# The middle-sum subtraction of the chunked recurrence, on POOL instead of VectorE

## The diff under test

The subtraction of steps 2 to 27 moves from VectorE's stream into POOL's (`level_offset`); VectorE keeps those of steps 0 and 1. POOL's loop over units is opened for the recurrence: `recurrence_units` alternates one or two subtractions with one weight split. POOL's subtraction waits until ScalarE has read the buffer two steps before (`e_ready`); VectorE's waited for its own product (`z_ready`).

```diff
--- before.py
+++ after.py
@@ -539,9 +539,33 @@
                 pool.tensor_tensor(h_lo[:, m, :], normed(m), h_hi[:, m, :].bitcast(F32), ALU.subtract)\
                     .then_inc(S("h_ready_pool"), 1)
 
+        def level_offset(step):
+
+            if step >= LV * CHUNKS:
+                return
+            c, n = step // LV, step % LV
+            half = LEVELS[n]
+            pool.wait_ge(S("e_ready"), 2 * step - 2)
+            b = B[:, :, c * P:(c + 1) * P].rearrange("p h (b t) -> p h b t", t=2 * half)
+            pool.tensor_tensor(g_e[:, step % 2, :].rearrange("p (h b t) -> p h b t", h=GH, t=2 * half), b,
+                               b[:, :, :, half:half + 1].broadcast_to([P, GH, P // (2 * half), 2 * half]),
+                               ALU.subtract).then_inc(S("offset_ready"), 1)
+
+        def recurrence_units():
+
+            pool.wait_ge(S("sums_copied"), ALL_CHUNKS)
+            for c in range(CHUNKS):
+                u = FIRST["branch"] + 4 * (c + 1)
+                for n in range(LV):
+                    level_offset(LV * c + n + 2)
+                    if n % 2 == 0 and (c < CHUNKS - 1 or n == 0):
+                        split(u + n // 2 + 1, (u + n // 2 + 1) % 4, 16 * ((u + n // 2 + 1) // 4 + 1))
+
         for u in range(4):
             split(u, u, 16)
-        stream(4, FIRST["up"] + 2)
+        stream(4, FIRST["branch"] + 5)
+        recurrence_units()
+        stream(FIRST["out_s"] + 2, FIRST["up"] + 2)
         residual_odd()
         low_odd()
         stream(FIRST["up"] + 2, UNITS)
@@ -1909,12 +1933,8 @@
             return t.rearrange("p (h b s t) -> p h b s t", h=GH, s=2, t=LEVELS[n])
 
         def offset(step):
-            if step >= LV * CHUNKS:
-                return
             c, n = step // LV, step % LV
             half = LEVELS[n]
-            if step >= 2:
-                dve.wait_ge(S("z_ready"), 2 * step - 2)
             b = B[:, :, c * P:(c + 1) * P].rearrange("p h (b t) -> p h b t", t=2 * half)
             vec.tensor_tensor(g_e[:, step % 2, :].rearrange("p (h b t) -> p h b t", h=GH, t=2 * half), b,
                               b[:, :, :, half:half + 1].broadcast_to([P, GH, P // (2 * half), 2 * half]),
@@ -2024,7 +2044,6 @@
                 step = LV * c + n
                 if step:
                     decayed(step)
-                offset(step + 2)
                 if step >= 1:
                     take(step - 1)
                 if n == 0:
```

## The program it belongs to

```python
def gla_chunked(q, k, v, g, s0, strict):          # o_f; o_b is the same on flipped inputs
    def step(s, inp):
        qc, kc, vc, gc = inp
        b = jnp.cumsum(gc, axis=1)
        o_inter = jnp.einsum('bihk,bhkv->bihv', qc * jnp.exp(b), s)
        decay = jnp.exp(jnp.where(mask, b[:, :, None] - b[:, None, :], -jnp.inf))
        att = jnp.einsum('bihk,bjhk,bijhk->bijh', qc, kc, decay)
        o_intra = jnp.einsum('bijh,bjhv->bihv', att, vc)
        ...
    ...
# o_gla = rmsnorm(o_f + o_b, g_head) * silu(og);  o_sc = sb * dwconv_row(sc * sx, w_sc, b_sc)
# x = x + gt1 * rmsnorm(concat(o_gla, o_sc) @ w_out, g_post_mix);  then a conv FFN, then block two
```

## Where the time went without the edit

| | us |
|---|---|
| median of 3 runs | 1450.05 |
| the runs | 1454.12, 1450.05, 1447.16 |
| span of the profiled execution | 1442.1 |
| busy: PE / DVE / POOL / ACT | 1376.0 / 894.5 / 838.7 / 398.1 |
| the moved line, `offset` (L1919, 28 instructions) | median 0.693, longest 2.336 |
| its first and last start in the span | 172.9, 305.1 |

### Its profile

One profiled execution on the slowest core, in us unless ns is written; L12 is line 12 of the kernel. 1 busy time (PEld: TensorE's weight loads), 2 busy tenths in 40 slices (PEclk: granted clock), 3 DMA queues, 4 the chain that ended last, 5 costly groups with the idle time before them and its releaser, 6 DMA issues.

```text
span 1442.1 us, 19719 instructions
## 1 busy us (share of the span) xinstructions
PE 1376.0 (95%) x6923; PEld 1110.6 (77%) x6923; DVE 894.5 (62%) x1274; ACT 398.1 (28%) x757; POOL 838.7 (58%) x651
## 2 busy tenths in 40 slices
PE   6999899989799999999999999999799999999998
PEld 4677678877488888887877888667588888888887
DVE  5696587763766666673128789635766888886000
ACT  3442223332422222201013202345513333332000
POOL 1343434426466666677756776433367777777775
PEclk9999999989899999999999999999999999999999
DMA  9466222112033333354332333211133333333332
GB/s 354 151 197 210 57 58 60 59 45 74 15 101 102 93 96 102 88 163 139 98 95 73 89 95 88 68 58 45 43 89 88 102 96 93 102 90 93 92 93 84
DMA packets 224459, 142.05 MB, mean 99 GB/s; under 512 B 5611, under 2 KB 211088, under 8 KB 224400
## 3 DMA queue, kind: packets, MB, share of 16 engines
q1 hardware_dynamic: 221333, 136.45, 31.6%
q10 hardware_dynamic: 3067, 4.78, 1.0%
HBM read 139.12 MB, written 2.10 MB: 98 GB/s over the span
## 4 chain that ended last, share of the span: by engine, by line
PE 83%; DVE 9%; issue 4%; POOL 2%; ACT 2%; DMA 0%; POOLq 0%; SPq 0%; DVEq 0%; ACTq 0%
PE ps L554 25%; PE ps L555 24%; PE ps L556 24%; PE ps L852 2%; POOL w_lo L517 1%; DVE norm_acc L1707 1%; DVE ada_acc L1804 1%; PE ps L1095 1%; PE ps L1111 1%; PE ps L1124 1%; DVE SS L2009 1%; ACT h_hi L1205 1%; PE ps L640 1%; POOL w_hi L514 1%; DVE xT L2180 1%
## 5 line engine op out<-in xcount | busy, mean ns | idle before, releaser
L517 POOL TENSOR_TENSOR w_lo<-raw,w_hi 128x1024 fp32r<-128x1024 f32 x213 | 535.8, 2516 | 17.8
L554 PE MATMUL ps<-h_hi,w_hi 128*128 128x512 f32 x1064 | 425.2, 400 | 14.2 <-DVE h_lo L1728 8.5
L556 PE MATMUL ps<-h_hi,w_lo 128*128 128x512 f32 x1064 | 417.1, 392 | 0.0
L555 PE MATMUL ps<-h_lo,w_hi 128*128 128x512 f32 x1064 | 416.9, 392 | 0.0
L513 POOL TENSOR_TENSOR w_hi<-raw,cst 128x16 fp32r<-128x16 f32 x213 | 63.9, 300 | 556.0 <-PE ps L556 501.7
L554 PEld LDWEIGHTS ps<-h_hi,w_hi 128*128 128x128 f32 x1064 | 201.1, 189 | 67.1 <-issue 17.7
L556 PEld LDWEIGHTS ps<-h_hi,w_lo 128*128 128x128 f32 x1064 | 201.1, 189 | 43.1
L514 POOL TENSOR_SCALAR w_hi<-raw 128x1008 fp32r<-128x1008 f32 x213 | 233.4, 1096 | 0.0
L555 PEld LDWEIGHTS ps<-h_lo,w_hi 128*128 128x128 f32 x1064 | 201.4, 189 | 39.2
L2098 DVE SCALAR_TENSOR_TENSOR f_acc<-ps,par,f_acc 128x441 f32<-128x441 f32 (+2 forms) x176 | 122.3, 695 | 50.2 <-ACT f_acc L1205 27.9
L554 PE MATMUL ps<-f_hi,w_hi 128*128 128x512 f32 x352 | 138.3, 393 | 0.6 <-POOL w_lo L517 0.5
(11 more groups left out here) (301 smaller groups left out, 1943.5 us busy)
## 6 DMA issues: line engine op xcount, KB each, us to landing
raw<-in_w_up SPq DMA_DIRECT2D x88, 512.0 KB, 3.7
raw<-in_w_in SPq DMA_DIRECT2D x59, 512.0 KB, 3.8
raw<-in_w_down SPq DMA_DIRECT2D x32, 512.0 KB, 3.6
ada_first<-in_w_ada SPq DMA_DIRECT2D x8, 1024.0 KB, 10.2
raw<-in_w_out SPq DMA_DIRECT2D x16, 512.0 KB, 3.6
v_tok<-in_w_ada SPq DMA_DIRECT2D x14, 512.0 KB, 5.0
raw<-in_w_down SPq DMA_DIRECT2D x16, 384.0 KB, 3.3
ada<-in_w_ada SPq DMA_DIRECT2D x10, 512.0 KB, 4.7
```

Of the source, the lines that this page charges most:

```text
L517: pool.tensor_tensor(w_lo[:, slot % 2, :], raw[:, slot, :], w_hi[:, slot % 2, :].bitcast(F32), ALU.subtract).then_inc(S("lo_split"), 1)
L554: nc.tensor.matmul(dst, lhs_hi, rhs_hi, start=first, stop=False)
L555: nc.tensor.matmul(dst, lhs_hi, rhs_lo, start=False, stop=False)
L556: return nc.tensor.matmul(dst, lhs_lo, rhs_hi, start=False, stop=last)
```

## Forecast, written ahead of the run

TensorE was taken to bound the recurrence over most of its length, with gaps only at the ends. Net gains of 1 us (first chunk) and about 1.3 us (last chunk) sum to 2.3 us, 0.2%: 1447.7 us, range 1441 to 1454.

## On the chip

Run time stayed within half a per cent, up by 0.36%.

| | before | changed |
|---|---|---|
| median of 14 runs, us | 1447.5 | 1454.61 |
| range of the runs, us | 1443.89 to 1454.68 | 1451.07 to 1456.24 |
| ratio, 95% interval | | 1.0036, 1.0024 to 1.0049 |
| profiled execution: own time and span, us | -, 1442.1 | 1454.71, 1452.9 |

The change made the kernel slower by 0.36%, which is 0.0036 x 1447.5 = 5.2 us, with an interval from 3.5 to 7.1 us. This ratio, put on record with its interval, is not the ratio of the two medians, which lie 7.1 us apart. Behind the recurrence the two profiled executions differ by 5.7 us more, in stretches where TensorE's granted clock differs (in the 200 us from 900 us on it was 1.00 before, and in the matching 200 us of the changed kernel, from 906 us on, 0.98), so their spans are not compared; the recurrence is compared by its own marks.

The account below looks back on a forecast made before the run.

Parts of the forecast that it names:

- nothing counts in the middle: Recurrence, 240 to 275 us: TensorE is busy for all 35.00 us, so nothing that VectorE sheds there can count.
- about 1.3 us for a subtraction on POOL: Moved subtractions: estimated about 1.3 us for 512 columns, from POOL's 2.67 us over 1024 columns.
- The splits do arrive in time: POOL's splits: should still arrive in time, as POOL is busy for only 15 of 35 us in the full stretch.
- the give-back in the first chunk: First chunk: moved subtractions block VectorE for up to 1.3 us each; about a third on the chain, some 1.7 us lost.
- The saving: First chunk, VectorE's chain from about 188 us: taking out four subtractions gives about 4 x 0.65 = 2.6 us.
- a gain of 1 us: First chunk, net: 2.6 us saved on VectorE's chain, some 1.7 us given back to blocking by POOL.
- the forecast gain of 1.3 us: Last chunk: without the 2.26 us subtraction the copy starts at once, convolution taps meet the split's rest; gain about 1.3 us.
- The way to a slower kernel: POOL's short-block subtractions cost 2.5 us, hold VectorE in the first chunk and delay splits: some 8 us more, to 1458 us.

## Looking back

### Why the prediction was wrong

The main cause: in the first chunk the subtractions that POOL (GpSimd) now does block VectorE's work on SBUF for longer than they spare it, and there VectorE sets TensorE's pace. VectorE's stretch from the fourth to the seventh of the chunk's seven levels grew from 17.86 to 20.33 us, TensorE's longest wait for it from 2.7 to 5.6 us, and the chunk from 41.85 to 45.56 us. The kernel became 0.36% slower (5.2 us), where 0.2% faster was forecast.

The forecast that nothing counts in the middle, because TensorE is full there, was right: chunks 1 and 2 take 70.00 us in both kernels. With the 19 later subtractions alone on POOL, the time was that of before (ratio 0.9993, 0.9979 to 1.0006).

The forecast of about 1.3 us for a subtraction on POOL was right as a mean, 1.28 us for 26 of them, but that was partly luck. The mean mixes two cases. 13 took 1.04 to 1.11 us, and 12 took 1.48 to 1.54 us; when one of these started, an instruction of VectorE with two SBUF operands had nearly 0.6 us still to run, and at the start of the 13 it had under 0.1 us or there was none. The splits do arrive in time, as forecast: no wait of TensorE for POOL shows in the recurrence.

The step that failed is the give-back in the first chunk. The forecast was that four moved subtractions could block VectorE for up to 1.3 us each, and that "if about a third of that falls on the chain, some 1.7 us are given back". The mechanism was the right one; its size was not. With VectorE doing all the subtractions and POOL doing those of the first chunk once more for nobody, VectorE's stretch grew by 21.85 - 17.86 = 4.0 us, where POOL did four of them.

The share was guessed and not read off the timeline. The kernel before already showed a larger one: a batch of state updates that started with 1.6 us of a split still to run took 1.45 us longer, so nearly all of the overlap fell on the chain. Read instruction by instruction against their undisturbed times, the four moved subtractions of the changed kernel held VectorE for 3.1 us in that stretch. The splits held it for 4.8 us, where they held it for 3.25 us before, and the forecast put this second part at nothing. Two moved subtractions go straight behind a split, so POOL subtracts for 5.3 us on end, and VectorE has its two query products and eight updates, all from SBUF, at just that time. The updates that slip out then meet the next split, and the batch took 5.90 us for 2.30.

The saving was forecast about right: VectorE gets from the decayed product to the copy behind it in 0.67 us where it took 1.40, so 0.73 us a subtraction for the forecast 0.65, and 2.2 us for the three in that stretch. So the net there was 3.1 + 1.55 - 2.2, about the measured loss of 2.5 us, where a gain of 1 us was forecast for the chunk.

The loss on TensorE was larger than on VectorE, 3.7 us for 2.5 us. TensorE's wait grew by 2.9 us, from 2.7 to 5.6, and after it the level product ran at a granted clock of 0.50 (1.2 GHz), 1.97 us for 1.11; the step that it begins took 7.25 us for 6.36. The prediction had no term for the clock. How much of the chunk is clock differs from execution to execution: with only the loop opened and VectorE's queue as before, the chunk took 43.92 us.

The Trainium skill, in "SBUF — State Buffer", section "Who interferes with whom", says that a VectorE instruction with two SBUF inputs contends with a GpSimd instruction that reads SBUF, and that the later one fully blocks. The trace agrees: a state update with a median of 0.35 us took up to 2.51 us beside POOL, while the products with one input in PSUM kept their 0.76 us for two.

In the last chunk the forecast gain of 1.3 us came to 0.5 us. The chain did lose the subtraction of 2.26 us: the second level product came 2.05 us behind the first, where it had come 3.45 us behind it. The forecast let the convolution taps behind it meet only the rest of the split. But POOL runs two subtractions straight behind its split there too, and the taps, 1.50 us before, took 2.29 us beside them. The changed kernel:

```profile
294.57 2.29 DVE L1992 SCALAR_TENSOR_TENSOR c_acc<-c_p,par,c_acc 128x504 f32<-128x504 f32 x2
...
294.79 2.97 POOL L550 TENSOR_TENSOR g_e<-B 128x512 f32<-128x512 f32 x2
```

The kernel before:

```profile
290.38 1.50 DVE L1972 SCALAR_TENSOR_TENSOR c_acc<-c_p,par,c_acc 128x504 f32<-128x504 f32 x2
```

So the third level product took 5.81 us for 5.04 and gave 0.8 of the 1.4 us back.

The way to a slower kernel that the prediction named was subtractions of 2.5 us on POOL that hold VectorE in the first chunk and delay splits. VectorE was held there, but by subtractions of the forecast length, and no split came late.

One part stays open. The recurrence is 3.2 us longer in the profiled executions (+3.7 and -0.5), just under the interval of 3.5 to 7.1 us for the whole kernel. With the first chunk's subtractions alone on POOL the loss was 3.3 us (0.7 to 5.9), and with the loop opened alone there was none. The granted clocks of the runs bear on the other 2 us: their mean was 0.9738 in the changed kernel and 0.9762 in the 32 runs of the kernel before that ran with the variants. An estimate compares at the same clock, by a straight line through the times and clocks of the 89 runs that list one, with an offset for each kernel. It puts the changed kernel 2.7 us above the kernel before (0.8 either way), the kernel with the first chunk's subtractions alone on POOL 2.5, and the one with them done twice 3.5, near VectorE's own delays of 2.5, 2.5 and 4.0 us; with the later subtractions alone it is level, and with the loop opened alone 1.0 under. So the rest of the loss goes with a lower clock; whether the change lowered it, by TensorE's longer waits, or the runs were taken on another occasion was not settled.

### What to carry to other kernels

An instruction moved from VectorE to POOL leaves VectorE's queue but can still hold it up: here VectorE's instructions with two SBUF operands stood still while POOL subtracted, for 1.05 us or more in place of a subtraction of 0.69 us. Move it only where VectorE is off the critical path, or works from PSUM at that time; read this off the timeline of the chain, instruction by instruction, and don't guess a share. Count also what the delayed chain runs into next, here the next split. The cheapest test is to let POOL do the work once more for nobody: it shows the price of blocking without the saving.

### What the runs showed of the hardware

Blocking is not proportional to overlap. A queue of short VectorE instructions gets through only in POOL's gaps: eight updates, 0.29 us apart where nothing disturbs them, took 5.90 us because two subtractions were ahead of them and a split came before the last was through. The two engines take turns, and POOL waits too: its subtraction took 1.05 us where a state update of VectorE had under 0.1 us left when it started, and 1.49 us where one of the query products, held until then, had nearly 0.6 us left. The split's low part shows the same, 2.34 to 2.41 us in the changed kernel's recurrence, where it took up to 2.79 us in the kernel before, beside VectorE's subtractions.
